# Layer norm from running sums of tiles and squares, tap matrices built on ScalarE, and relu evictions ahead of the squares

**Trace summary.** How to read it: one execution, slowest core, us unless ns; L and a number is a source line. 1 busy time by engine, 2 the same in 40 slices (tenths; PEclk the granted TensorE clock), 3 DMA queues, 4 the chain that set the end, 5 groups by cost and what they waited for, 6 DMA issues and landing times.

```text
span 2322.3 us, 31326 instructions
## 1 busy us (share of the span) xinstructions
PE 2212.4 (95%) x11982; PEld 1864.6 (80%) x11982; DVE 1370.6 (59%) x1796; ACT 794.8 (34%) x1100; POOL 719.5 (31%) x417
## 2 busy tenths in 40 slices
PE   6999899899999999998999999999997999799997
PEld 5887588899999999784447888887886888688885
DVE  5789842745444444544663745645327551799997
ACT  3211143111111112325663211212323533677775
POOL 1133304233333334322335344444442234111111
PEclk8999979999999999999999999999998999899999
DMA  9699931622222222120002333333231134599996
GB/s 312 198 274 275 284 104 55 262 64 64 63 63 63 63 64 73 57 64 1 10 1 64 101 97 93 99 91 113 74 94 56 60 86 154 204 394 406 399 406 251
DMA packets 254616, 328.53 MB, mean 141 GB/s; under 512 B 15022, under 2 KB 200879, under 8 KB 242231
## 3 DMA queue, kind: packets, MB, share of 16 engines
q1 hardware_dynamic: 242524, 291.65, 38.2%
q0 software_dynamic: 6688, 25.69, 2.9%
q10 hardware_dynamic: 5307, 9.83, 1.1%
HBM read 299.16 MB, written 27.98 MB: 141 GB/s over the span
## 4 chain that ended last, share of the span: by engine, by line
PE 84%; DVE 8%; DMA 3%; ACT 2%; POOL 1%; issue 1%; ACTq 0%; SPq 0%; POOLq 0%; DVEq 0%
PE acc L632 47%; PE acc L3059 8%; PE pb L3077 4%; PE acc L2566 3%; PE pa L2795 2%; PE acc L2781 2%; DMA mod_raw<-in_w_mod 2%; PE pb L2808 2%; PE acc L686 2%; PE acc L668 2%; PE pb L2517 1%; PE acc L2630 1%; DVE hid_hi L1857 1%; PE pa L2456 1%; PE acc L715 1%
## 5 line engine op out<-in xcount | busy, mean ns | idle before, releaser
L571 POOL TENSOR_TENSOR wlo<-raw,whi 128x1024 fp32r<-128x1024 f32 x192 | 480.0, 2502 | 1031.7 <-ACT whi L560 1011.9
L560 ACT ACTIVATE whi<-raw 128x1024 fp32r<-128x1024 f32 x188 | 199.1, 1060 | 892.6 <-PE acc L632 830.5
L632 PE MATMUL acc<-ah,whi 128*128 128x384 f32 (+1 forms) x1256 | 393.3, 361 | 2.6 <-DVE sg L2054 2.6
L632 PE MATMUL acc<-al,whi 128*128 128x384 f32 (+1 forms) x1256 | 388.5, 357 | 0.0
L632 PE MATMUL acc<-ah,wlo 128*128 128x384 f32 (+1 forms) x1256 | 388.4, 357 | 0.0
L632 PEld LDWEIGHTS acc<-ah,whi 128*128 128x128 f32 x1256 | 230.4, 189 | 30.4 <-issue 10.6
L632 PEld LDWEIGHTS acc<-ah,wlo 128*128 128x128 f32 x1256 | 231.3, 188 | 20.1
L632 PEld LDWEIGHTS acc<-al,whi 128*128 128x128 f32 x1256 | 231.1, 188 | 20.1 <-issue 0.5
L1877 DVE SCALAR_TENSOR_TENSOR x<-acc,mod,x 128x512 f32<-128x512 f32 (+1 forms) x174 | 109.7, 658 | 232.2 <-PE acc L632 232.1
L1060 DVE TENSOR_TENSOR expert_lo<-expert_pair,expert_hi 128x1024 fp32r<-128x1024 f32 x192 | 224.4, 1219 | 14.5 <-ACT expert_hi L1055 14.5
L1055 ACT ACTIVATE expert_hi<-expert_pair 128x1024 fp32r<-128x1024 f32 x192 | 201.4, 1059 | 63.5 <-PE acc L3059 40.0
(11 more groups left out here) (495 smaller groups left out, 3672.4 us busy)
## 6 DMA issues: line engine op xcount, KB each, us to landing
raw<-in_w_ff SPq DMA_DIRECT2D x128, 512.0 KB, 3.9
mod_raw<-in_w_mod SPq DMA_DIRECT2D x80, 512.0 KB, 7.9
expert_pair<-in_expert_w_gate SPq DMA_DIRECT2D x32, 1024.0 KB, 7.8
expert_pair<-in_expert_w_up SPq DMA_DIRECT2D x32, 1024.0 KB, 7.5
expert_pair<-in_expert_w_down SPq DMA_DIRECT2D x32, 1024.0 KB, 7.2
raw<-in_w_in SPq DMA_DIRECT2D x30, 512.0 KB, 3.8
raw<-in_conv_w_pw SPq DMA_DIRECT2D x24, 512.0 KB, 12.2
expert_rows_dram<-zero_rows POOLq DMA_DIRECT2D x1, 12288.0 KB, 38.1
```

The source lines that it names most:

```text
L560: e.eng.activation(whi[e.n["q"] % 2][:, :], raw[r][:, :], ACT.Copy).then_inc(S["hi_ready"], 1)
L571: e.eng.tensor_tensor(wlo[b][:, :], raw[e.n["g"] % RING][:, :], whi[b][:, :].bitcast(F32), ALU.subtract).then_inc(S["lo_ready"], 1)
L632: ins = e.eng.matmul(o, w, m, start=keys.index(key) == n, stop=len(keys) - 1 - keys[::-1].index(key) == n)
```

**Starting point.**

| | us |
| --- | --- |
| median of 3 runs | 2323.17 (2319.16 to 2323.88) |
| the profiled execution | 2324.08 |
| its span in the profile | 2322.3 |
| TensorE matmul busy | 2212.4 (95%) |
| VectorE busy | 1370.6 (59%) |
| ScalarE busy | 794.8 (34%) |
| GpSimd busy | 719.5 (31%) |
| share of TensorE in the chain that ended last | 84% of the span |
| share of VectorE in that chain | 8% of the span |

**Reference program.**

```python
def layer_norm(x, g, b):
    xf = x.astype(jnp.float32)
    mu = jnp.mean(xf, axis=-1, keepdims=True)
    var = jnp.mean(jnp.square(xf - mu), axis=-1, keepdims=True)
    y = (xf - mu) * lax.rsqrt(var + NORM_EPS)
    return (y * g.astype(jnp.float32) + b.astype(jnp.float32)).astype(x.dtype)

def conv_module(h, w_pw1, w_dw, b_dw, ln_g, ln_b, w_pw2):
    u = h @ w_pw1
    a, gate = jnp.split(u, 2, axis=-1)
    u = a * jax.nn.sigmoid(gate)
    u = lax.conv_general_dilated(
        u, w_dw[:, None, :].astype(u.dtype), window_strides=(1,),
        padding=[(CONV_PAD, CONV_PAD)], dimension_numbers=('NWC', 'WIO', 'NWC'),
        feature_group_count=D_MODEL) + b_dw
    u = jax.nn.silu(layer_norm(u, ln_g, ln_b))
    return u @ w_pw2

def sq_relu_mlp(h, w1, w2):
    return jnp.square(jax.nn.relu(h @ w1)) @ w2
```

**Change tried.**

- The mean of the squares is taken from the uncentred tiles. ScalarE squares each tile of the convolution as it comes out (`square_tile`), GpSimd keeps a running sum of squares (`add_square_tile`) beside its running sum of tiles, and TensorE sums two tiles over channels, where it summed eight. The variance is mean of squares less square of mean, held at 0 or above.
- VectorE centres five tiles before the variance and three behind it, beside ScalarE's root. The root is spread into another bank. Modulation chunk 20 moves behind the spreading, so that two chunks (20, 21) lie between it and the second projection.
- The tap matrices are built by ScalarE instead of GpSimd. The last tile's shifted rows have a buffer of their own.
- In the head of both feed-forwards, the relu of the early parts and of two late parts (`positive`) comes before any square.
- The modulation sums and scales ahead of the first head go in front of the split norm; the zero rows are set behind the head, and GpSimd's DMA of them is issued four weight splits later.
- In the split norm ScalarE takes at most two late squares before the early root, where it took up to five.

```diff
+        ahead = min(2, FIRST_SPLIT[n])
+        for i in range(ahead):
             square_late(i)
         e.eng.wait_ge(S["root_in_early"], early + 1)
...
+        for i in range(ahead, FIRST_SPLIT[n]):
+            square_late(i)
...
+        def place_taps(i):
+
+            if i >= 2:
+                act.wait_ge(S["conv_summed"], i - 1)
+            for j in range(TAP_BLOCKS[i]):
+                by = stacked_taps(by_vector(i) + SHIFTS * j, i)
+                for g in range(4):
+                    ins = act.activation(tap_rows[i % 2][:, j, 32 * g:32 * g + 32], mod_pick[:, :], ACT.Copy,
+                                         scale=by[:, g:g + 1])
+            ins.then_inc(S["diag_ready"], 1)
+
+        def square_tile(i):
+
+            act.wait_ge(S["cv_ready"], i + 1)
+            if i >= 2:
+                act.wait_ge(S["ln_added"], i - 1)
+            act.activation((sq_tile if i else sq_sum)[:, :], cv[:, i, :], ACT.Square).then_inc(S["ln_sq_ready"], 1)
...
-        with e.loop(KT) as i:
-            act.wait_ge(S["centred"], i + 1)
-            act.activation(tile_of(sq, i, slice(0, TOK)), tile_of(cv, i, slice(0, TOK)), ACT.Square
-                           ).then_inc(S["ln_sq_ready"], 1)
+        square_tile(KT - 1)
         root(e, 2, token_stat[:, 0:TOK // P])
...
+        def add_square_tile(i):
+
+            pool.wait_ge(S["ln_sq_ready"], i + 1)
             if i >= 2:
+                pool.wait_ge(S["ln_added"], i - 1)
+            pool.tensor_tensor(sq_sum[:, :], sq_sum[:, :], sq_tile[:, :], ALU.add).then_inc(S["ln_added"], 1)
...
+        split_only(e, 4, low)
         pool.wait_ge(S["prepared"], 4)
         pool.dma_start(yo_d.rearrange("(j p) d -> p j d", p=P),
...
         dve.wait_ge(S["stat_ready"], 2)
-        with e.loop(KT) as i:
-            TT(tile_of(cv, i, slice(0, TOK)), tile_of(cv, i, slice(0, TOK)), token_cols(pa), ALU.subtract
-               ).then_inc(S["centred"], 1)
-        inverse_root(e, 3, FULL, 2, sums=acc[0])
+        dve.wait_ge(S["ln_sq_ready"], KT - 1)
+        for i in range(5):
+            centre(i)
+        mean, less = tmp[:, 0:6], tmp[:, 8:14]
+        dve.wait_ge(S["stat_ready"], 3)
+        e.step(dve.tensor_copy(mean, acc[0][:, 512:518]))
+        e.step(STT(out=less, in0=mean, scalar=-1.0, in1=mean, op0=ALU.mult, op1=ALU.mult))
+        e.step(TT(token_stat[:, 0:6], acc[0][:, 0:6], less, ALU.add))
+        e.step(TS(token_stat[:, 0:6], token_stat[:, 0:6], 0.0, EPS, ALU.max, ALU.add))
+        reciprocal_for_root(e, token_stat[:, 0:6])
+        for i in range(5, KT):
+            centre(i)
...
             def head():
+
+                def positive(values, j, s0, s1):
+                    free_unit(e, TS(parts[j][:, s0:s1], values, 0.0, None, ALU.max))
+
+                def square(j, s0, s1):
+                    e.step(TT(tmp2[:, s0:s1], parts[j][:, s0:s1], parts[j][:, s0:s1], ALU.mult))
+                    e.step(dve.tensor_copy(hid_hi[0][:, j, s0:s1], tmp2[:, s0:s1]))
+                    return TT(hid_lo[0][:, j, s0:s1], tmp2[:, s0:s1], hid_hi[0][:, j, s0:s1].bitcast(F32), ALU.subtract)
+
+                parts = (rstd, tmp, tmp3)
                 for j in range(SPLIT_SLOTS):
                     values = early_cols(n, take_unit(e)) if j < 2 else after_unit(e, third_cols())
-                    square_of_relu(values, 0, j, EARLY[n][0], EARLY[n][1])
-                for j in range(SPLIT_SLOTS):
-                    square_of_relu(late_cols(n, take_unit(e)), 0, j, LATE[n][0], LATE[n][1]).then_inc(S["hid_ready"], 1)
-                    e.n["g"] += 1
-                    e.n["q"] += 1
+                    positive(values, j, EARLY[n][0], EARLY[n][1])
+                for j in range(2):
+                    positive(late_cols(n, take_unit(e)), j, LATE[n][0], LATE[n][1])
+                dve.wait_ge(S["acc_free"], e.at("u", 2))
+                for j in range(2):
+                    square(j, EARLY[n][0], EARLY[n][1])
+                    square(j, LATE[n][0], LATE[n][1]).then_inc(S["hid_ready"], 1)
+                positive(late_cols(n, take_unit(e)), 2, LATE[n][0], LATE[n][1])
...
+                if n == 1:
+                    dve.memset(zero_rows[:, :], 0.0).then_inc(S["prepared"], 1)
...
-        split_norm(1, 4, 3, 2, to_stream_part(16), AFFINE[1])
-        modulation(21, 3, late_rows(21, 3))
+        modulation(20, 4, late_rows(20, 4))
         dve.wait_ge(S["mod_added"], 24)
         e.step(scales(3, 1, 4, V_N2B))
+        split_norm(1, 4, 3, 2, to_stream_part(16), AFFINE[1])
 
         operand_done(e, 3)
-        dve.memset(zero_rows[:, :], 0.0).then_inc(S["prepared"], 1)
...
-        pe.wait_ge(S["mod_copied"], 19)
-        mod_chunk(20, acc[1][:, 0:512])
-        sum_over_channels(e, sq)
+        pe.wait_ge(S["cv_added"], KT)
+        sum_over_channels(e, cv_sum, acc[0][:, 512:518])
+        pe.wait_ge(S["ln_added"], KT - 1)
+        sum_over_channels(e, sq_sum, acc[0][:, 0:6]).then_inc(S["stat_ready"], 1)
+        spread_root_of_mean(e, FULL, 2, pbk)
+        pe.wait_ge(S["centred"], KT)
         turn_mod(18, late_rows(18, 1))
-        spread_root_of_mean(e, FULL, 2)
         turn_mod(19, late_rows(19, 1))
-        turn_mod(20, late_rows(20, 1))
-        mod_chunk(21, pbk[:, 0:512])
+        mod_chunk(20, pa[:, 0:512])
+        mod_chunk(21, acc[1][:, 0:512])
+        pe.wait_ge(S["mod_copied"], 22)
```

More of the change, by code:

```diff
@@ L214, in _build @@
     qk_gain = sb("qk_gain", [P, 2])
-    third_hi = sb("third_hi", [P, D], F32R)
+    third_at = region(D * 4)
+    third_hi = sb("third_hi", [P, D], F32R, third_at)
     e_at = region(20480)
@@ L219, in _build @@
     hid_lo = [sb(f"hid_lo{b}", [P, 4, TOK], F32R, h_at + (2 + b) * 4 * TOK * 4) for b in range(2)]
-    sq = sb("sq", [P, KT, TOK], at=h_at)
     squares = [sb(f"squares{b}", [P, TOK], at=u_at + 18432 + 3072 * b) for b in range(2)]
@@ L246, in _build @@
     tap_rows = [sb(f"tap_rows{b}", [P, max(TAP_BLOCKS[b::2]), P], at=h_at + 16384 + 2048 * b) for b in range(2)]
-    shifted = sb("shifted", [P, 4, PAD + CTX + PAD + LAT + 6], at=e_at)
+    shifted = [sb(f"shifted{n}", [P, 4, PAD + CTX + PAD + LAT + 6], at=at) for n, at in enumerate((e_at, al_at + 8192))]
+    sq_sum = sb("sq_sum", [P, TOK], at=third_at)
+    sq_tile = sb("sq_tile", [P, TOK], at=e_at + 12864)
     zero_rows = sb("zero_rows", [P, D], at=u_at)
@@ L722, in product_wide, with sum_over_channels @@
             e.n["u"] += 2
[L724 to L731, removed]
+    def sum_over_channels(e, src, dst):
+        for b in range(TOK // P):
+            ins = e.eng.matmul(dst, src[:, b * P:b * P + P], to_token_column(b), start=b == 0, stop=b == 5)
+        return ins
     def take_unit(e):
@@ L760, in late_rows @@
         at = 512 + 8 * (n - LAST_CHUNKS[0])
-        return pbk[:, at:at + 8 * count]
+        return pa[:, at:at + 8 * count]
     def to_token_column(b):
@@ L825, in split_norm_act @@
                              ).then_inc(S["sq_early"], 1)
-        for i in range(FIRST_SPLIT[n]):
+        ahead = min(2, FIRST_SPLIT[n])
+        for i in range(ahead):
             square_late(i)
@@ L895, in spread_mean, with spread_root_of_mean @@
         spread_root_of_mean(e, segs, k_root)
-    def spread_root_of_mean(e, segs, k_root):
+    def spread_root_of_mean(e, segs, k_root, bank=pa):
         e.eng.wait_ge(S["root_out"], k_root)
         for b in range(segs[0][0] // P, TOK // P):
-            ins = e.eng.matmul(pa[:, CTX + b * P:CTX + b * P + P], token_stat[:, b:b + 1].to_broadcast([P, P]),
+            ins = e.eng.matmul(bank[:, CTX + b * P:CTX + b * P + P], token_stat[:, b:b + 1].to_broadcast([P, P]),
                                mats[:, M_ID, :], start=True, stop=True)
@@ L1094, in stack_rows @@
             sp.wait_ge(S["gated_out"], 16 * (i + 1))
-            if i:
+            if 0 < i < KT - 1:
                 sp.wait_ge(S["conv_summed"], i)
@@ L1098, in stack_rows @@
             for n in range(SHIFTS):
-                sp.dma_start(shifted[32 * n:32 * n + 32, :, 0:width],
+                sp.dma_start(shifted[i == KT - 1][32 * n:32 * n + 32, :, 0:width],
                              bass.AP(u_t, by_vector(i) + n, [[u_rows, 32], [32 * u_rows, 4], [1, width]])
@@ L1122, in _ @@
         mod_load(e, 22)
+        load_pw(22)
         mod_load(e, 23)
-        load_pw(22)
         load_pw(23)
@@ L1288, in take_taps @@
             act.activation(taps[i % 2][:, TAPS:TAPS + 1], cols[:, bias:bias + 1], ACT.Copy).then_inc(S["taps_ready"], 1)
+        def place_taps(i):
[12 more added lines that the diff above has]
+            act.activation((sq_tile if i else sq_sum)[:, :], cv[:, i, :], ACT.Square).then_inc(S["ln_sq_ready"], 1)
         take_taps(0)
+        act.wait_ge(S["prepared"], 3)
+        place_taps(0)
         for i in range(KT):
@@ L1300, in _ @@
                 copy_row(chunks[0], pa[:, 0:512])
+                place_taps(i + 1)
                 take_taps(i + 1)
+                if i:
+                    square_tile(i - 1)
```

(79 more changed lines are left out.)

**Estimate beforehand.** The prediction took the chain that ended last as the bound: TensorE in the layer norm, VectorE at the first feed-forward's head. Gains of 10 + 7 + 2.5 + 9 + 1 - 2 = 27.5 us went with a forecast of 2296 us, 2285 to 2308.

**Effect.** The edit saved 1.0% of the run time.

The kernel with the change takes 2297.68 us (median of 4 runs, 2294.3 to 2300.55) against 2321.76 us before (2319.16 to 2323.88): a ratio of 0.9896, 95% interval 0.9877 to 0.9915, so 1.0% faster. The profiled execution has a span of 2297.2 us, 25.1 us less than before.

A forecast was written before the change was run, and what follows sets the result against it.

The forecast's parts named there:

- First head: Head of first feed-forward: relus first remove 7 of 7.4 us idle TensorE time; the part behind needs 2.5 us less.
- Earlier root: Split norm: taking the early root sooner on ScalarE was claimed to be worth about 1 us.
- Second head: Head of second feed-forward: about 13 of 20.3 us waiting for relus lie outside the first head; 9 us taken as gain.
- Layer norm: Sum over channels loses 13.0 us; modulation chunk 20 costs 3.1, last additions 1, less a centring gain: net 10 us.
- The moved DMA: First feed-forward's loop: VectorE's 6 us stall beside GpSimd's DMA of zero rows returns, mostly in slack, costing 2 us.
- The way to a slower time: Convolution: ScalarE's taps and squares delay modulation row copies 5 us in each of seven tiles, 35 us, giving 2331; slower 0.03.

**Why the total came out as forecast, and which terms did not.**

The forecast was 2296 us (2285 to 2308), faster; 2297.68 us were measured. The total and its direction were right, and so were the two places named, the layer norm and the head of the first feed-forward. That the total fits to 2 us is partly luck: one term was too small by 4.5 us, two were too large by 3 and about 4, a cost of 2 us was allowed that does not show, and 3 us were lost to the clock in the attention, for which there was no term.

**The main cause.** Of the 25.1 us between the two traces, 15.2 come from the split norm and the head of the first feed-forward, which computes its first three products in an early and a late part of the tokens. There TensorE waited 7.4 us for VectorE to free a bank and 2.6 us for an early root, and behind each of these waits it ran at a granted clock of 0.69 and 0.88 of full speed. With only the relus put ahead of the squares the kernel took 2306.65 us against 2319.25, a ratio of 0.9940, and the first whole product came 9.6 us sooner behind the late scaling. With only ScalarE's squares put behind the early root the same stretch was 5.5 us shorter, and in its one run the kernel took 2316.99 us against 2319.25. So the order of VectorE's work is the largest part: 9.6 us in this head, and 5.2 more up to the second feed-forward with the same edit. The layer norm comes next, with 7.0 us by the two traces. A kernel with all of the change but the layer norm and what goes with it gave 2305.79 us, 0.30% behind the whole change, with intervals that overlap.

**First head (forecast 7 us of idle time and 2.5 us of clock): right.** 9.6 us were measured with the relus alone. The order is the cause, not the DMA of zero rows beside which one cast took 6.08 us: with the DMA moved and the order left as it was, GpSimd's two weight splits held up other operations instead, and 4.3 of the 7.4 us of idle time stayed. A reason for such blocking is stated by the Trainium skill: by "SBUF — State Buffer", section "Who interferes with whom", a VectorE cast or tensor_scalar in a 2-port mode, or an operation with two SBUF inputs, shares ports with GpSimd as an exclusive lock. The traces agree: in the kernel before, the cast began at 419.16 and ended at 425.24 us, GpSimd's work at 425.08; the relus, which read PSUM, were not held up (0.41 to 0.43 us each beside a split in the changed kernel). GpSimd and VectorE in the kernel before (start us, length us, engine, line, operation, tiles):

```profile
418.71 1.67 POOL L1636 DMA_DIRECT2D expert_rows_dram<-zero_rows  x1 [13.91 <-DVE zero_rows L1895]
420.40 4.68 POOL L571 TENSOR_TENSOR wlo<-raw,whi 128x1024 fp32r<-128x1024 f32 x2
```

```profile
419.16 6.08 DVE L1857 CAST hid_hi<-tmp 128x256 fp32r<-128x256 f32 x1
```

**Earlier root (forecast 1 us): too small.** With that edit alone the stretch was 5.5 us shorter. The forecast left out that the clock falls behind TensorE's wait of 2.6 us: the following 54 matmuls took 14.60 us, and 12.29 us at a granted clock of 1.00 with the wait gone. The same clock effect was counted for the third late part (0.69) and left out here. Its size varies: with the same wait of 2.6 us the 54 matmuls took 13.58 us with only the zero rows moved and 13.17 with only the relus moved.

**Second head (forecast 9 us): too large.** The step that failed is the reading of one row: "idle before it 20.3 us, 4 times" for the line of the split products. That line holds matmuls and weight loads, and a wait of TensorE stands in it once for each. Split by engine, with who waited for the relu:

```profile
  PEld acc L2566: 10.5, 2
  PE acc L2566: 9.8, 2
```

Of the 9.8 us of the matmuls 7.4 lie in the first head, so 2.4 were left for the second, not 13. They went (0.2 left), and the third late part behind them fell from 4.62 to 3.08 us. The chains of the kernel before and of the changed one:

```profile
1294.76 4.62 PE acc L2566 x24
```

```profile
1271.47 3.08 PE acc L2625 x24
```

From the start of the second split norm to the first whole product behind it the time fell by 5.2 us, from 47.63 to 42.47, and to 42.26 with the relus alone. The long stretch that holds this head became only 2.0 us shorter, since the attention in it took 3.2 us longer at a lower granted clock, with the same waits of TensorE.

**Layer norm (forecast 10 us): 7.0.** The forecast took 13.0 us off the sum over channels and gave back 3.1 for modulation chunk 20 and 1 for the last additions; that leaves 8.9, and the step up to 10 was put down to the centring without a price. The sum fell by more, from 17.32 to 3.0 us. Two things had no term. TensorE waits 4.0 us for the root, where a turn of modulation rows filled that time before; 2.0 us of it are one VectorE operation of 6 elements held up beside GpSimd. And the second projection's stretch became 2.5 us longer: TensorE waits 0.4 us once more in it, one more turn (0.8 us) lies in it, and chunk 23 took 2.88 us instead of 1.85. Chunk 20 behind the spreading took 3.57 us for the 3.1 forecast; the turns and the two chunks ran at a granted clock of 0.58 there, 9.5 us in all, about as low as in the kernel before (0.53 between the sum and the projection).

With chunk 20 put back into the wait for the root, the kernel took 2289.25 us, and the second projection started 6.2 us sooner. Most of that goes with the clock, which was 1.00 there from the turns on. Whether the chunk in the wait keeps it up is open: the clock also rose, to 0.95, in a run of the changed kernel in which only one operand of a short VectorE operation was read from PSUM. The Trainium skill, "TensorE: Matmul & The Clock Gate", section "What's actually happening", says that the throttled clock is the default and that activity releases it. The traces agree in part: the stage begins behind a wait of TensorE, but one of 4.0 us in the trace at 0.58 and of 3.6 us in that at 0.95.

**The moved DMA (forecast 2 us of cost): none seen.** In the changed kernel GpSimd issues it at 435.69 us beside VectorE's slack in the feed-forward. From the first whole product of that feed-forward to the products that open the next attention it took 510.98 us in the kernel before and in the changed one (437.52 to 948.50 and 414.68 to 925.66), and 510.95 to 510.98 in all eight kernels that were run, with the DMA in its old place or moved.

**The way to a slower time (ScalarE's queue delays the modulation rows along the convolution): did not occur.** The mean starts at 283.33 us, against 283.86 before.

**What to carry to other kernels.**

When an engine frees banks for another, do first all that reads the banks, into as many buffers as it takes, and the arithmetic on them later: here that alone gave 0.6% of the whole kernel. Price a wait of TensorE with the clock of the work behind it, by a window over that work, and expect it to differ from trace to trace. Before idle time of a line goes into a sum, split it by engine, since matmuls and weight loads each count the same wait.

**What the runs showed of the hardware.**

A short VectorE operation can be held up behind more than one GpSimd instruction: the cast of 256 elements, 0.29 us elsewhere, lasted 6.08 us, through a DMA issue of 1.67 us and two weight splits of 4.68 us in all. And in the one run that tried it, an operation taken out of such a collision handed it to the next: with a PSUM operand the square of the mean fell from 2.18 to 0.17 us, and the tensor_scalar behind it rose from 0.17 to 1.79 us.

TensorE's granted clock can differ between kernels in work that is the same: the attention took 303.1 us in the kernel before and 306.3 in the changed one, with waits of 17.8 and 17.9 us. A difference of 3 us in one stretch of two traces is therefore not yet an effect of an edit.
